# Causal score groups of a two-block transformer kernel: a bank laid out in three blocks, the mask behind the scores, one maximum per token tile

## The chip, the cores and the metric

The kernel runs on one core of one Trainium2 chip. The metric is the device time of one execution in microseconds (us). The kernel before takes 2225.98 us, the median of three runs (2224.84 to 2226.51). The profiled execution took 2227.1 us, and the trace spans 2225.3 us of it.

## The reference

Two transformer blocks run over 256 tokens (two token tiles of 128) with 1024 channels. Only three attentions of the first block are causal and bear on this change. `T` is 256 and `dh` is 64.

```
# layer 0, even_mixer
fox_attention:  s = q.k * dh**-0.5 + (c[query] - c[key])     # c = cumsum(log_f) per head, 8 heads
                p = softmax(where(key <= query, s, -inf));  o = p @ v
nsa_attention:  8 heads, three softmaxes each:
                compressed keys (15 of them, mask by block end), selected keys, window keys
                # with T = 256 selected and window are plain causal attention over the 256 keys
# layer 1, diff_mixer
diff_attention: a1 = softmax(causal(q1.k1 * scale));  a2 = softmax(causal(q2.k2 * scale))
                o = (a1 - lam * a2) @ v                      # 8 heads
```

With two query tiles, the key tile 1 lies wholly in the future for query tile 0. So of the four 128x128 score blocks of a head, one is never used, two are diagonal and one is free of masking.

## The kernel before

All matrix products run on TensorE (PE). The weights are split into a rounded part and a rest: ScalarE (ACT) makes `w_hi` (line 484), VectorE (DVE) makes `w_lo` (line 472), and PE multiplies three products per block (lines 643 to 645). Most of the time goes there.

`attention(groups, pT, ...)` runs a list of groups. A group is two score matrices, j = 0 and 1, each in one PSUM bank of 128 x 512 fp32. There are 20 causal groups: 4 of the fox heads (with `decay`), 8 of the selected and window heads, and 8 of the diff heads. Four groups of compressed keys (15 keys wide) have the mask `SHORT`, and the memory and neighbourhood attentions have no mask matmul. For each group the engines do this:

- `scores` (PE): the mask, an identity `bf_ident` times a bf16 table, starts both banks (line 895, 512 columns each). Fox groups add `decay` (line 900, 512 columns each, a broadcast over both token tiles). Then come four products of queries and keys (line 905), of 128 keys for token tile 0 and 256 for token tile 1. The first three write with the layout `view(i, j)`: two tiles of 256 columns.
- `maxed` (DVE): one reduction of 128x512 to 128x2 per bank (line 938). Columns 128 to 255 belong to the block that is never used, and hold only mask and decay.
- `exped` (ACT): exponentials from the bank (line 968), `normed` (DVE, lines 989 to 1004), `turned` (PE, transposes of line 1019), `copied` (ACT line 1032 and DVE line 1038), `summed` (PE, lines 1063 and 1069).

The loop at the end of `attention` sets the order by hand: each engine has one queue in program order and waits on semaphores. Between the steps, `fill` puts pieces of other work into the queues: matrix products of the same stage and, on ACT and DVE, the splitting of the next weights. In the fox groups five pieces stand at each of two places, in the first diff groups three. The queue of pieces runs dry before the last selected, window and diff groups.

At the start, `masks` (line 1658) casts the bf16 mask table and `sum_log_f` (lines 1829 to 1837) makes `c3`, the three bf16 parts of the negative cumulated log forget gate.

## Time and profile before

| what | value |
|---|---|
| median of 3 runs | 2225.98 us (2224.84 to 2226.51) |
| profiled execution | 2227.1 us, span 2225.3 us |
| PE busy | 2087.3 us (94%) |
| DVE busy | 1260.5 us (57%) |
| ACT busy | 1035.6 us (47%) |
| mean granted TensorE clock | 0.963 |
| fox, selected and window groups | about 65 to 206 us from the start |
| diff groups | about 495 to 567 us from the start |

Busy PE time is modelled from starts, and pipelined matmuls overlap; so the price of a matmul is read here from the starts of neighbours. An idle time in brackets is the engine's own, before that instruction, with what ended it.

### The profile page before, as it was taken

What the parts mean: (1) busy time and instruction counts of PE and PEld (TensorE: products, weight loads), DVE (VectorE), ACT (ScalarE), POOL (GpSimd) and SP (SyncE); (2) the same over time, 40 slices, a digit from 0 to 9 for tenths busy, and PEclk for the clock granted to TensorE, in tenths of its full rate; (3) what the DMA queues carried; (4) which work ended last, traced back from release to release, by engine and by line L of the source; (5) the groups of instructions that cost most, each with busy time, mean ns of one, the idle gap of its engine ahead of it and who ended that gap; (6) DMA issues with size and microseconds to landing.
All of it is one profiled execution on the core that took longest, in us unless ns stands there. A gap on an engine that the chain in (4) does not pass through costs nothing.

```text
span 2225.3 us, 26765 instructions
## 1 busy us (share of the span) xinstructions
PE 2087.3 (94%) x9932; PEld 1694.5 (76%) x9932; DVE 1260.5 (57%) x1822; ACT 1035.6 (47%) x1635; POOL 140.3 (6%) x148
## 2 busy tenths in 40 slices
PE   6989799999799999999988989999999989899999
PEld 6865688877678878887767678888888767677887
DVE  4646654577655555555755655555455666655544
ACT  5544643455454454444553435445344445444443
POOL 0000100000000000002120100000000311110000
PEclk9978999999989999999889799999999999999999
DMA  7420465553345555555532345555555453434552
GB/s 261 149 90 28 134 204 189 189 180 105 95 142 189 189 168 192 188 189 159 171 105 66 129 146 175 189 189 172 188 189 170 131 179 100 142 107 158 189 189 95
DMA packets 247640, 346.12 MB, mean 156 GB/s; under 512 B 28180, under 2 KB 177496, under 8 KB 247512
## 3 DMA queue, kind: packets, MB, share of 16 engines
q1 hardware_dynamic: 246680, 342.92, 47.6%
q0 software_dynamic: 544, 1.29, 0.3%
q8 instruction: 81, 1.33, 0.2%
q14 instruction: 47, 0.39, 0.0%
q10 hardware_dynamic: 288, 0.21, 0.0%
HBM read 343.32 MB, written 2.33 MB: 155 GB/s over the span
## 4 chain that ended last, share of the span: by engine, by line
PE 43%; issue 6%; DVE 2%; ACT 1%; POOL 1%; DVEq 0%; ACTq 0%; POOLq 0%
PE bank L643 13%; PE bank L645 13%; PE bank L644 13%; PE bank L1210 1%; POOL o_buf L2347 1%; PE bank L578 1%; DVE w_lo L472 1%; PE bank L905 1%; PE bank L2672 0%; PE bank L2678 0%; ACT h_hi L1351 0%; PE bank L1069 0%; PE bank L2629 0%; PE bank L1019 0%; ACT w_hi L484 0%
## 5 line engine op out<-in xcount | busy, mean ns | idle before, releaser
L472 DVE TENSOR_TENSOR w_lo<-raw,w_hi 128x2048 fp32r<-128x2048 f32 (+5 forms) x480 | 739.9, 1561 | 402.7 <-ACT w_hi L484 402.2
L643 PE MATMUL bank<-w_hi,h_hi 128*128 128x512 f32 (+4 forms) x1936 | 768.3, 397 | 55.9 <-issue 16.6
L645 PE MATMUL bank<-w_hi,h_lo 128*128 128x512 f32 (+4 forms) x1936 | 752.9, 389 | 0.0
L644 PE MATMUL bank<-w_lo,h_hi 128*128 128x512 f32 (+4 forms) x1936 | 751.9, 388 | 0.0
L484 ACT CAST w_hi<-raw 128x2048 fp32r<-128x2048 f32 (+5 forms) x480 | 618.3, 1315 | 261.8 <-PE bank L645 260.6
L643 PEld LDWEIGHTS bank<-w_hi,h_hi 128*128 128x128 f32 x1936 | 372.1, 192 | 140.2 <-issue 20.7
L645 PEld LDWEIGHTS bank<-w_hi,h_lo 128*128 128x128 f32 x1936 | 371.0, 192 | 72.7
L644 PEld LDWEIGHTS bank<-w_lo,h_hi 128*128 128x128 f32 x1936 | 373.0, 193 | 67.1
L643 PE MATMUL bank<-w_hi,ff_hi 128*128 128x512 f32 x528 | 206.1, 390 | 0.0
L645 PE MATMUL bank<-w_hi,ff_lo 128*128 128x512 f32 x528 | 205.6, 389 | 0.0
L644 PE MATMUL bank<-w_lo,ff_hi 128*128 128x512 f32 x528 | 205.5, 389 | 0.0
L1189 ACT ACTIVATE ff_silu<-bank,rs 128x256 f32<-128x256 f32 x132 | 56.2, 473 | 206.0 <-PE bank L645 206.0
L1221 ACT CAST ff_hi<-bank 128x512 fp32r<-128x512 f32 x66 | 38.7, 587 | 226.9 <-PE bank L1210 226.9
L643 PEld LDWEIGHTS bank<-w_hi,ff_hi 128*128 128x128 f32 x528 | 99.1, 188 | 21.0 <-DVE ff_lo L1226 0.7
L645 PEld LDWEIGHTS bank<-w_hi,ff_lo 128*128 128x128 f32 x528 | 99.1, 188 | 20.7
L644 PEld LDWEIGHTS bank<-w_lo,ff_hi 128*128 128x128 f32 x528 | 99.2, 188 | 20.3
L1226 DVE TENSOR_TENSOR ff_lo<-bank,ff_hi 128x512 fp32r<-128x512 f32 x66 | 45.6, 690 | 121.5 <-ACT ff_hi L1221 121.5
L1198 DVE SCALAR_TENSOR_TENSOR ff_hid<-bank,rs,ff_silu 128x256 f32<-128x256 f32 x132 | 58.5, 480 | 92.2 <-ACT ff_silu L1189 92.2
L785 POOL TENSOR_TENSOR rs<-rs,const 128x1 f32<-128x1 f32 (+3 forms) x39 | 39.6, 1016 | 1006.8 <-DVE rs L780 915.6
L1351 ACT ACTIVATE h_hi<-bank,cols 128x128 fp32r<-128x128 f32 x192 | 52.2, 389 | 40.9 <-PE bank L1334 40.9
L905 PE MATMUL bank<-kT,qT 64*128 64x256 f32 (+2 forms) x320 | 64.2, 448 | 6.1 <-DVE w_lo L472 2.2
L768 ACT ACTIVATE z<-bank,rs 128x512 f32<-128x512 f32 (+5 forms) x35 | 21.9, 626 | 92.6 <-PE bank L645 92.5
(267 smaller groups left out, 1630.0 us busy)
## 6 DMA issues: line engine op xcount, KB each, us to landing
raw<-in_ffn_w SPq DMA_DIRECT2D x176, 512.0 KB, 4.5
raw<-in_w_in SPq DMA_DIRECT2D x52, 1024.0 KB, 5.4
raw<-in_ffn_w SPq DMA_DIRECT2D x44, 1024.0 KB, 4.9
raw<-in_ffn_wg SPq DMA_DIRECT2D x44, 512.0 KB, 4.0
raw<-in_ffn_wu SPq DMA_DIRECT2D x44, 512.0 KB, 5.0
raw<-in_ffn_wd SPq DMA_DIRECT2D x22, 1024.0 KB, 4.8
raw<-in_od_w_in SPq DMA_DIRECT2D x12, 1024.0 KB, 5.1
raw<-in_w_out SPq DMA_DIRECT2D x8, 1024.0 KB, 5.1
```

What stands on the lines that cost most here:

```text
L472: dve.tensor_tensor(lo_[:, cs], raw_[:, cs], hi[:, cs].bitcast(F32), ALU.subtract).then_inc(*dve_did.up())
L484: act.copy(hi[:, cs], raw_[:, cs]).then_inc(*act_did.up())
L643: pe.matmul(out, x_hi, u.hi[:, k, cols_], start=start, stop=False)
L644: pe.matmul(out, x_hi, u.lo[:, k, cols_], start=False, stop=False)
L645: return pe.matmul(out, x_lo, u.hi[:, k, cols_], start=False, stop=stop)
L785: pool.tensor_tensor(dst, dst, C("minus_half")[:, 0:n], ALU.pow).then_inc(*pool_did.up())
L905: mm = pe.matmul(view(i, j)[:, tt, 0:g["n"][tt]], l, r, start=(m == 0 and not masked), stop=(m == len(pairs) - 1), skip_group_check=True)
L1189: act.activation(ff_silu[:, c % 2, tt, :], bank.t[:, 0:FF_CHUNK], ACT.Silu, scale=r(tt)).then_inc(*act_did.up())
L1198: dve.scalar_tensor_tensor(ff_hid[:, c % 2, tt, :], bank.t[:, FF_CHUNK:2 * FF_CHUNK], r(tt), ff_silu[:, c % 2, tt, :], ALU.mult, ALU.mult) ...
L1221: act.copy(ff_hi[:, c % 2, :, :], ps).then_inc(*act_did.up())
L1226: dve.tensor_tensor(ff_lo[:, c % 2, :, :], ps, ff_hi[:, c % 2, :, :].bitcast(F32), ALU.subtract).then_inc(*dve_did.up())
L1351: act.activation(h_hi[:, k0 + b, ts_], bank.t[:, b * P:(b + 1) * P], ACT.Copy, scale=gains[b]).then_inc(*act_did.up())
```

## The change

In the 20 causal groups the order on PE is turned round and the bank is laid out anew. Token tile 0 has only its 128 live columns, at 128 to 255; token tile 1 has columns 256 to 511. So columns 0 to 127 are not written. The products of queries and keys come first (token tile 0 starts the bank), then decay over the 384 columns 128 to 511, and last the mask on the diagonal blocks alone (columns 128 to 255 and 384 to 511, 256 columns). The maximum is taken per token tile, over 128 and 256 columns. The mask table shrinks to 128x128 and is read through a broadcast; a second copy of `c3`, `c3_short`, holds the 128 columns of tile 0 ahead of the 256 of tile 1. Groups with the mask `SHORT` get the new order, but keep their layout and their single reduction.

```diff
+        c3_short = sb("c3_short", [PARTS_C, P + T], BF16)
-        bf_causal = sb("bf_causal", [P, TT * T], BF16)
+        bf_causal = sb("bf_causal", [P, P], BF16)
...
+            def tile(i, j, tt):
+                n = groups[i]["n"]
+                at = (T - n[0], T)[tt] if n[0] == P else tt * T
+                return st[i]["banks"][j].t[:, at:at + n[tt]]
+
+            def diagonal(i, j):
+                return view(i, j)[:, :, P:T]
...
-                    if masked:
-                        for j in range(2):
-                            pe.matmul(view(i, j)[:, :, 0:g["mask"].shape[2]], bf_ident[:, :], g["mask"],
-                                      start=True, stop=False, skip_group_check=True)
-                    if g.get("decay"):
-                        for j in range(2):
-                            l, r = g["decay"](j)
-                            pe.matmul(view(i, j), l, r, start=False, stop=False, skip_group_check=True)
                     for tt in range(TT):
                         for j in range(2):
                             pairs = g["qk"](j, tt)
                             for m, (l, r) in enumerate(pairs):
-                                mm = pe.matmul(view(i, j)[:, tt, 0:g["n"][tt]], l, r, start=(m == 0 and not masked),
-                                               stop=(m == len(pairs) - 1), skip_group_check=True)
+                                mm = pe.matmul(tile(i, j, tt), l, r, start=(m == 0 and (tt == 0 or not masked)), stop=(m == len(pairs) - 1 and not masked),
+                                               skip_group_check=True)
+                    if g.get("decay"):
+                        for j in range(2):
+                            l, r = g["decay"](j)
+                            pe.matmul(st[i]["banks"][j].t[:, P:2 * T], l, r, start=False, stop=False, skip_group_check=True)
+                    if masked:
+                        for j in range(2):
+                            w = g["mask"].shape[2]
+                            mm = pe.matmul(diagonal(i, j) if w == P else view(i, j)[:, :, 0:w], bf_ident[:, :], g["mask"],
+                                           start=False, stop=True, skip_group_check=True)
                     mm.then_inc(*pe_did.up())
...
-                            dve.tensor_reduce(peak, view(i, j)[:, :, 0:nmax], AX.X, ALU.max,
-                                              negate=True).then_inc(*dve_did.up())
+                            if g["n"][0] == g["n"][1]:
+                                dve.tensor_reduce(peak, view(i, j)[:, :, 0:nmax], AX.X, ALU.max,
+                                                  negate=True).then_inc(*dve_did.up())
+                            else:
+                                for tt in range(TT):
+                                    dve.tensor_reduce(peak[:, tt:tt + 1], tile(i, j, tt), AX.X, ALU.max,
+                                                      negate=True).then_inc(*dve_did.up())
...
-                            act.activation(p, p if g.get("bias") else view(i, j)[:, tt, 0:n], ACT.Exp,
+                            act.activation(p, p if g.get("bias") else tile(i, j, tt), ACT.Exp,
...
-                dve.tensor_copy(bf_causal[:, :], causal).then_inc(*dve_did.up())
+                dve.tensor_copy(bf_causal[:, :], causal[:, 0:P]).then_inc(*dve_did.up())
...
+                    dve.wait_ge(*dve_did.now())
+                    dve.tensor_copy(c3_short[:, 0:P], c3[:, 0:P]).then_inc(*dve_did.up())
+                    dve.tensor_copy(c3_short[:, P:P + T], c3[:, :]).then_inc(*dve_did.up())
```

On PE, the third fox group of the program, between two pieces of the projection, stands so before (`bf_causal` is the mask, `c_86` is `c3`, the size is that of the output):

```order
L645 MATMUL bank<-w_hi,h_lo 128x434
L880 UNCONDITIONAL_BRANCH
L895 MATMUL bank<-bf_causal,bf_ident 128x512 x2
L900 MATMUL bank<-c_86,c_row 128x512 x2
L905 MATMUL bank<-kT,qT 128x128 x2
L905 MATMUL bank<-kT,qT 128x256 x2
L663 UNCONDITIONAL_BRANCH
L643 MATMUL bank<-w_hi,h_hi 128x434
```

and so with the change, where `c_short` is `c3_short`:

```order
L646 MATMUL bank<-w_hi,h_lo 128x434
L889 UNCONDITIONAL_BRANCH
L906 MATMUL bank<-kT,qT 128x128 x2
L906 MATMUL bank<-kT,qT 128x256 x2
L911 MATMUL bank<-c_short,c_row 128x384 x2
L915 MATMUL bank<-bf_causal,bf_ident 128x2x128 x2
L664 UNCONDITIONAL_BRANCH
L644 MATMUL bank<-w_hi,h_hi 128x434
```

The mask has moved from the head to the end of the group and from 512 to 256 columns per bank, and decay from 512 to 384; the four products and the neighbours on both sides are as they were.

On DVE, in the selected and window groups, the maximum of one group stands between the weight split and the rest of other groups; before:

```order
L472 TENSOR_TENSOR w_lo<-raw,w_hi 128x512
L916 UNCONDITIONAL_BRANCH
L938 TENSOR_REDUCE jobstat<-bank 128x2
L916 UNCONDITIONAL_BRANCH
L938 TENSOR_REDUCE jobstat<-bank 128x2
L1035 UNCONDITIONAL_BRANCH
L1038 COPY gain<-bank 128x384
```

and with the change:

```order
L473 TENSOR_TENSOR w_lo<-raw,w_hi 128x512
L926 UNCONDITIONAL_BRANCH
L953 TENSOR_REDUCE jobstat<-bank 128x1 x2
L926 UNCONDITIONAL_BRANCH
L953 TENSOR_REDUCE jobstat<-bank 128x1 x2
L1050 UNCONDITIONAL_BRANCH
L1053 COPY gain<-bank 128x384
```

Each reduction of a bank has become two, at the same place in the queue.

At the start, DVE makes the decay table ahead of a copy of the turned queries; with the change:

```order
L1846 SCALAR_TENSOR_TENSOR c_rest<-bank,c_86 72x256
L1850 CAST c_86<-c_rest 8x256 x2
L1852 TENSOR_TENSOR c_86<-c_rest,c_86 8x256
L1855 COPY c_short<-c_86 72x128
L1856 COPY c_short<-c_86 72x256
L586 UNCONDITIONAL_BRANCH
L594 TENSOR_SCALAR qT<-bank 128x512
```

The two copies into `c_short` are new; before, the branch to the copy of the queries follows the third row at once.

## Rows read from the trace of the kernel before

**Rows 1.** The page: busy time of the engines, and the chain's shares.

```profile
PE 2087.3 (94%) x9932; PEld 1694.5 (76%) x9932; DVE 1260.5 (57%) x1822; ACT 1035.6 (47%) x1635; POOL 140.3 (6%) x148
...
PE 43%; issue 6%; DVE 2%; ACT 1%; POOL 1%; DVEq 0%; ACTq 0%; POOLq 0%
```

**Rows 2.** Stretches: length, PE, PEld, DVE, ACT, POOL busy, clock, DMA share, GB/s.

```profile
62.00:95.00 33.00, 31.25 (x176) 25.47 (x175) 18.77 (x36) 15.19 (x45) 0.00 (x0) 1.00 0.48 151
95.00:121.00 26.00, 22.92 (x134) 19.08 (x132) 20.99 (x53) 19.39 (x45) 2.83 (x12) 1.00 0.52 163
121.00:157.00 36.00, 33.49 (x185) 26.36 (x186) 13.65 (x36) 11.14 (x25) 0.00 (x0) 0.76 0.26 88
157.00:206.00 49.00, 41.57 (x267) 25.44 (x265) 33.30 (x125) 26.04 (x111) 0.00 (x0) 0.77 0.04 12
495.00:536.00 41.00, 40.52 (x212) 31.42 (x212) 27.07 (x60) 23.90 (x65) 0.00 (x0) 1.00 0.45 149
536.00:543.00 7.00, 6.52 (x42) 5.09 (x42) 4.31 (x12) 2.39 (x6) 0.00 (x0) 1.00 0.15 30
543.00:567.00 24.00, 18.28 (x142) 14.65 (x141) 19.91 (x56) 15.60 (x54) 1.65 (x1) 1.00 0.04 16
```

**Rows 3.** Timeline of PE, one fox group: start, length, engine, line, operation.

```profile
74.56 0.36 PE L645 MATMUL bank<-w_hi,h_lo 128*128 128x434 f32 x1
74.76 0.60 PE L895 MATMUL bank<-bf_causal,bf_ident 128*128 128x512 bf16 x2
75.20 0.60 PE L900 MATMUL bank<-c,c_row 72*128 72x512 bf16 x2
75.73 0.93 PE L905 MATMUL bank<-kT,qT 64*128 64x128 f32 x8
76.59 0.46 PE L643 MATMUL bank<-w_hi,h_hi 128*128 128x434 f32 x1
76.89 0.36 PE L644 MATMUL bank<-w_lo,h_hi 128*128 128x434 f32 x1
```

**Rows 4.** Timeline, start of the kernel: mask table, decay table, and PE behind them.

```profile
33.24 0.43 DVE L1658 CAST bf_causal<-const 128x512 bf16<-128x512 f32 x1
33.59 0.17 DVE L1659 CAST bf_short<-const 128x30 bf16<-128x30 f32 x1
...
42.48 0.44 PE L643 MATMUL bank<-w_hi,h_hi 128*128 128x386 f32 x1 [2.90 <-DVE w_lo L472]
...
57.85 0.42 DVE L1837 TENSOR_TENSOR c<-c_rest,c 8x256 bf16<-8x256 f32 x1
...
62.23 1.97 DVE L472 TENSOR_TENSOR w_lo<-raw,w_hi 128x1736 fp32r<-128x1736 f32 x1 [0.71 <-ACT w_hi L484]
```

**Rows 5.** Timeline, between the fox groups and the first selected group.

```profile
104.72 0.88 DVE L634 SCALAR_TENSOR_TENSOR h_lo<-bank,cols,h_hi 128x256 fp32r<-128x256 f32 x2 [1.08 <-ACT h_hi L618]
...
121.62 0.71 PE L895 MATMUL bank<-bf_causal,bf_ident 128*128 128x512 bf16 x2 [3.24 <-DVE w_lo L472]
```

**Rows 6.** Timeline, a selected group at the lower clock, and the maximum behind it.

```profile
187.59 1.06 PE L895 MATMUL bank<-bf_causal,bf_ident 128*128 128x512 bf16 x2
188.58 1.65 PE L905 MATMUL bank<-kT,qT 64*128 64x128 f32 x8
...
190.28 1.29 DVE L938 TENSOR_REDUCE jobstat<-bank 128x2 f32<-128x512 f32 x2 [0.37 <-PE bank L905]
```

**Rows 7.** Groups on DVE in 169 to 190.2 us: count, busy us, mean ns, idle before.

```profile
L938 DVE TENSOR_REDUCE jobstat<-bank 128x2 f32<-128x512 f32 x8 | 5.1, 684 | 0.0
...
L938 DVE TENSOR_REDUCE jobstat<-bank 128x2 f32<-128x30 f32 x4 | 0.7, 183 | 0.0
```

**Rows 8.** Stretches in which DVE hardly pauses.

```profile
169.00:190.20 21.20, 18.74 (x138) 10.94 (x134) 18.80 (x66) 13.88 (x60) 0.00 (x0) 0.84 0.09 26
543.30:559.50 16.20, 12.87 (x100) 9.94 (x100) 14.47 (x42) 11.86 (x45) 1.65 (x1) 1.00 0.04 15
```

**Rows 9.** Timeline of DVE, the step into the last diff groups.

```profile
542.14 1.29 DVE L472 TENSOR_TENSOR w_lo<-raw,w_hi 128x512 fp32r<-128x512 f32 x2 [2.42 <-ACT w_hi L484]
543.35 1.28 DVE L938 TENSOR_REDUCE jobstat<-bank 128x2 f32<-128x512 f32 x2
```

More of the change, by code:

```diff
@@ L1657, in _ @@
                 dve.wait_ge(*more_landed.now())
-                dve.tensor_copy(bf_causal[:, :], causal).then_inc(*dve_did.up())
+                dve.tensor_copy(bf_causal[:, :], causal[:, 0:P]).then_inc(*dve_did.up())
                 dve.tensor_copy(bf_short[:, 0:TT * NC], C("cmp")).then_inc(*dve_did.up())
-        CAUSAL = bf_causal[:, :].rearrange("p (t k) -> p t k", t=TT)
+        CAUSAL = bf_causal[:, :].unsqueeze(1).broadcast_to([P, TT, P])
         SHORT = bf_short[:, 0:TT * NC].rearrange("p (t k) -> p t k", t=TT)
@@ L2056, in decay @@
                 def decay(j, hp=hp):
-                    return (c_row[:, 2 * hp + j:2 * hp + j + 1].broadcast_to([PARTS_C, P]),
-                            c3[:, :].unsqueeze(1).broadcast_to([PARTS_C, TT, T]))
+                    return c_row[:, 2 * hp + j:2 * hp + j + 1].broadcast_to([PARTS_C, P]), c3_short[:, :]
                 at = EV["fv"] + 2 * hp * HD
```

## The prediction

> **What bounds the kernel now.** I read the page first. PE is busy for 94% of the span, and in the chain of work that ended last nearly all that has an engine's name is PE [rows 1]. That chain is broken near the middle of the program, so for the attention stages I went on to busy time by stretches and to the timeline. The reader is to see in the stretches that the 20 causal groups lie in three kinds of stage [rows 2]. In 62 to 95 us (the four fox groups) and 495 to 543 us (the first five diff groups) PE is busy for 31.25 of 33 and for 47.0 of 48 us at the full clock: what PE is spared there, the stage is spared. In 121 to 157 us (the first two selected and window groups) PE is busy for 33.5 of 36 us at a mean granted clock of 0.76, so it is the bound at a worse rate. In 157 to 206 us (the other six) and 543 to 567 us (the last three diff groups), where the side work has run dry, PE pauses, and DVE is the one without a pause: 18.80 of 21.20 us and 14.47 of 16.20 us [rows 8]; its waits there are those of one small DVE operation for the one before it. There a shorter PE step brings little, and a shorter DVE step counts.
>
> The sum is made against the profiled execution, 2227.1 us, which is 1.1 us over the median of the runs, 2226.0 us.
>
> **PE, the price of a column.** In a fox group the mask's two matmuls start at 74.76 and decay's at 75.20: 0.44 us for 1024 columns, 0.22 us per matmul [rows 3]. The new mask has half the columns: 0.22 us less per group. Decay goes from 1024 to 768 columns: a quarter of 0.44, 0.11 us less. So a fox group on PE gets 0.33 us shorter, another causal group 0.22 us. At the lower clock (1.2 instead of 2.4 GHz) the same mask and the switch to the products take 0.99 us [rows 6] against 0.53 us for the equally long decay step at full clock [rows 3]: there the saving is 0.43 us.
>
> **PE, the new order.** Decay to the products takes 0.53 us where mask to decay takes 0.44, and the first projection matmul behind the products takes 0.30 where a 434-column one takes 0.20 [rows 3]: each change between full-height matmuls and the 64-row products costs about 0.1 us. Before, a group has two such changes (into the products behind mask or decay, out of them into the next work). After, it has two as well (into them from the previous work, out of them into decay or mask). I take zero, between 0.1 us lost and 0.1 us gained per group; over the eleven groups in which PE decides, that is 1.1 us either way. What the products wait for (queries, keys, banks) is what the mask ahead of them waited for, since all waits stand before the first matmul. The maximum still waits for the last matmul, now a mask.
>
> **DVE, the maximum.** A reduction of 512 columns takes 684 ns, one of 30 takes 183 [rows 7], so a column costs 1.04 ns and 128 and 256 columns cost about 285 and 418 ns. Two in a row take 1.29 us [rows 6], so the second starts 0.60 us after the first, and some 80 ns of each lie under its neighbour. If that holds for the short ones, a bank costs 0.205 + 0.338 = 0.54 us instead of 0.60, and a group 0.12 us less. If nothing overlapped, a bank would cost 0.70 us and a group 0.2 us more. I take the first, since pairs of the same instruction show the overlap.
>
> The Trainium skill speaks against this term ("VectorE: DVE Perf Modes", the section on the TRN2 errata): a fixed latency, 120 cycles of 0.96 GHz for a PSUM source, is paid by each instruction and exposed between instructions, so splitting one operation pays it twice. By that a bank goes from 658 to 650 ns only, the DVE term vanishes, and the whole sum below is some 1 us smaller. The trace agrees that a fixed part exists (183 ns for 30 columns), but shows 80 ns of it hidden.
>
> **The start.** The cast of the mask table (0.43 us for 512 columns [rows 4]) becomes one of 128 columns; between the 0.17 us of the 30-column cast beside it and 0.43, in proportion, 0.23. DVE goes from there through the log forget gate to the weight split on which PE waits 2.90 us at 42.48 [rows 4], so 0.2 us are gained. The two copies into the new decay table and the wait ahead of them are added behind 57.85. Each lies between the 0.17 us of 30 columns and the 0.42 us of 256 columns of fp32 input [rows 4], both between 0.34 and 0.84; I take 0.5 us for the two with the wait, since their input has half the bytes. The operations queued behind them are the copy of the queries and a weight split; the next split starts at 62.23 after DVE sat idle for 0.71 us waiting for ACT [rows 4], and that idle time hides them, but for 0.1 us at the upper end. Without that cover they would cost 0.5 us.
>
> **The sum by stage.**
> - Start: 0.2 us.
> - Fox: four groups by 0.33, 1.3 us. Does it survive? At 121.62 PE has sat idle for 3.24 us until a DVE operation [rows 5]. DVE has worked without a pause from 104.72, and there it had waited for ACT [rows 5], which rounds what PE has just transposed behind a projection. So the whole DVE stretch moves forward with PE, and the 3.24 us stay as long.
> - First two selected and window groups: PE decides, at a clock between the two; the mean of 0.22 and 0.43 for each, 0.65 us.
> - The other six: PE's saving is mostly hidden under DVE. Four maxima lie in 169 to 190.2 us (eight reductions [rows 7]), 0.48 us; at 190.28 DVE waits 0.37 us for the group whose mask ran at the lower clock [rows 6], and that group saves 0.43, so 0.37 goes; the last maximum gives 0.12. Together 0.97 us.
> - First five diff groups: 5 by 0.22, 1.1 us. At 542.14 DVE had been idle for 2.42 us for a weight cast that follows PE [rows 9], so this reaches DVE.
> - Last diff groups: four maxima from 543.35 on [rows 9] in a stretch that DVE fills [rows 8], 0.48 us.
>
> That is 4.7 us: 2222.4 us for the profiled execution, 2221.3 us for the median. Behind the attentions nothing gives it back that I can see: weights are long landed (a DMA share of 0.04 in the last stretch of either attention [rows 2]).
>
> **Rivals.**
> The two short reductions cost what the long one costs, or more. For it: the fixed part of a reduction, 183 ns at 30 columns [rows 7], is paid twice. Against it: the overlap in pairs [rows 6]. Of the sum 1.1 us go (nine maxima), which gives 2222.4 us; with nothing overlapped another 1.8 us go, 2224.2 us.
>
> The fox saving is swallowed ahead of the selected groups. For it: PE waits 3.24 us for DVE there, and DVE and ACT are busy for 21 and 19.4 of 26 us [rows 2, 5]. Against it: the wait at 104.72. The sum loses 1.3 us: 2222.6 us.
>
> The clock falls in the last diff groups, and the kernel gets slower. The masks are the part of a causal group that fills the whole array with dense work, and the change takes half of them away just where PE already pauses. For it: in 157 to 206 us, where PE is busy for 41.6 of 49 us, the granted clock is 0.77 in the mean [rows 2]. Against it: in 543 to 567 us the clock is 1.00 though PE is busy for 18.3 of 24 us only, and at half clock PE fills up, after which it has risen again. PE's 12.87 us in 543.3 to 559.5 [rows 8] would take 25.7, 9.5 us more than the stretch has now; 2221.3 + 9.5 is 2230.8 us. It decides the sign from the point where 4.7 us are lost, which is a mean clock below about 0.7 there; a single short fall would cost some 2 to 3 us and leave 2224 us.
> The Trainium skill ("TensorE: Matmul & The Clock Gate", Part 1) has the throttled clock as the default, which activity releases; by that, taking activity away is a risk, and the rows at 0.77 agree.
>
> **How the numbers follow.** About 0.2%, 4.5 us, is what a measurement of this kernel can tell from no change, and my sum stands just past it. The forecast as worked out, within 1.3 us, has a chance of 0.58; the costlier reductions 0.17; the swallowed fox saving 0.13; a single short fall of the clock 0.08; the fall that makes it slower 0.04. Of the forecast's 0.58 some 0.46 lie beyond 4.5 us; all of the next three lie within. So faster is 0.48, same 0.48, slower 0.04. The range goes from 2218.8 (the forecast with 1.1 us gained by the new order and 1.4 us by stretches at the lower clock that end sooner) to 2224.4 us (the rivals on the same side); outside it lies mainly the fall of the clock.
>
> **What would show it.** Masks at 0.11 us apart at full clock, in groups 0.22 and 0.33 us shorter from first matmul to next work; pairs of reductions that take 0.54 us per bank; the first selected group starting some 1.5 us sooner, the first matmul after the selected and window groups 3.1 us sooner than before, and the diff stage 1.6 us shorter. The forecast is wrong if the changes into and out of the products cost more than 0.1 us over before, if the clock in 121 to 206 or in 543 to 567 us moves by more than 0.05, or if the reductions take 0.6 us per bank or more.

## The result, and the profile after

The kernel with the change takes 2211.31 us, the median of eight executions (2209.82 to 2223.3), against 2226.10 us of the kernel before (eight, 2223.58 to 2229.21). The ratio is 0.9935, 95% interval 0.9921 to 0.995: 14.8 us less, where 4.7 were forecast, and below the range of 2218.8 to 2224.4. The sign was right and the size was not.

The profiled execution of the kernel after is its longest, 2223.3 us with a span of 2221.4, and the seven others lie between 2209.8 and 2213.6. So this profile alone can't show where 14.8 us went; a second one, of an execution of 2216.51 us, stands beside it below (`after_third`, the same kernel, run again with the experiments).

The page of the kernel after, busy time and shares of the chain; they answer to [rows 1]:

```profile
PE 2079.4 (94%) x9932; PEld 1694.0 (76%) x9932; DVE 1255.7 (57%) x1864; ACT 1035.3 (47%) x1635; POOL 142.0 (6%) x148
...
PE 80%; issue 7%; DVE 7%; ACT 4%; POOL 2%; DMA 0%; ACTq 0%; DVEq 0%; POOLq 0%
```

PE is 8 us less busy with the same number of matmuls, and DVE, with 42 instructions more, 5 us less. PE is still the bound.

The same matmuls of the projections can be found in every trace. The table cuts the program at eight of their starts (in the kernel before at 68.69, 210.46, 498.14, 639.27, 1252.33, 1276.94, 1955.71 and 1978.63 us) and gives the lengths between them in us; `after_late23` is an experiment below.

| stage, by its time in the kernel before | before | after | after_third | after_late23 |
|---|---|---|---|---|
| start, first fox groups: 0 to 69 | 68.69 | 70.96 | 70.84 | 67.77 |
| fox, selected, window groups: to 210 | 141.77 | 136.70 | 136.67 | 136.40 |
| rest of layer 0: to 498 | 287.68 | 287.56 | 287.61 | 287.12 |
| diff groups and what follows them: to 639 | 141.13 | 138.91 | 138.90 | 140.93 |
| layer 1, and second block up to its scores: to 1252 | 613.06 | 612.30 | 612.29 | 616.81 |
| scores of the memory attention, layer 0: to 1277 | 24.61 | 16.77 | 16.80 | 24.63 |
| to 1956 | 678.77 | 679.92 | 682.72 | 681.72 |
| scores of the memory attention, layer 1: to 1979 | 22.92 | 32.13 | 22.63 | 22.63 |
| rest | 246.62 | 246.18 | 246.19 | 246.16 |
| span | 2225.25 | 2221.43 | 2214.65 | 2224.17 |

Up to 639 us, where all that the change touches lies, the kernel after is 5.1 us shorter (639.27 against 634.13). That is near the 4.7 of the sum, but not part by part: the start is 2.3 us longer, the next stage 5.1 and the one with the diff groups 2.2 us shorter. The other large differences, 7.8 us less and 9.2 us more, lie in two stretches of the memory attention in the second block, which the change does not touch. These are the timelines of PE at the two stretches, start, length and the idle time before in brackets; in the kernel before:

```profile
1256.30 16.48 PE L905 MATMUL bank<-kT,qT 128*128 128x256 f32 x32 [0.96 <-DVE w_lo L472]
...
1959.92 10.08 PE L905 MATMUL bank<-kT,qT 128*128 128x256 f32 x32 [1.21 <-DVE w_lo L472]
```

and in the kernel after:

```profile
1250.34 10.08 PE L906 MATMUL bank<-kT,qT 128*128 128x256 f32 x32 [0.92 <-ACT w_hi L485]
...
1947.31 16.83 PE L906 MATMUL bank<-kT,qT 128*128 128x256 f32 x32 [1.20 <-DVE w_lo L473]
```

The work is the same and the pauses ahead of it are alike (0.96 and 0.92 us, 1.21 and 1.20 us), but the length is 10.1 or 16.5 to 16.8 us. The stretches with their granted clock (the last number but two) of the kernel before:

```profile
127.30:166.30 39.00, 35.02 (x184) 27.58 (x183) 12.35 (x36) 14.33 (x36) 0.00 (x0) 0.74 0.24 81
166.30:210.50 44.20, 38.86 (x246) 23.66 (x245) 31.66 (x117) 23.22 (x101) 0.00 (x0) 0.77 0.05 13
498.10:566.60 68.50, 62.21 (x374) 49.52 (x373) 50.05 (x125) 39.54 (x118) 1.65 (x1) 1.00 0.27 85
1256.30:1272.80 16.50, 16.50 (x33) 7.24 (x33) 2.21 (x5) 4.01 (x10) 0.00 (x0) 0.57 0.19 66
1959.90:1970.00 10.10, 10.08 (x33) 4.79 (x33) 2.22 (x5) 4.02 (x10) 0.00 (x0) 1.00 0.32 104
```

and of the kernel after, the same five places:

```profile
128.60:164.50 35.90, 31.55 (x183) 25.39 (x183) 11.62 (x37) 14.15 (x36) 0.00 (x0) 0.81 0.26 88
164.50:207.70 43.20, 38.32 (x247) 23.23 (x246) 31.05 (x131) 23.41 (x101) 0.00 (x0) 0.77 0.04 13
495.20:563.30 68.10, 62.19 (x375) 51.15 (x373) 49.49 (x139) 39.89 (x120) 1.65 (x1) 0.97 0.26 86
1250.30:1260.40 10.10, 10.06 (x33) 4.79 (x33) 2.22 (x5) 4.05 (x10) 0.00 (x0) 1.00 0.30 106
1947.30:1963.80 16.50, 16.49 (x32) 7.32 (x32) 2.22 (x5) 4.01 (x10) 0.00 (x0) 0.56 0.18 64
```

A long score stretch at 0.57 lasts 16.5 us, one at 1.00 lasts 10.1. PE is busy throughout in both. The 0.57 is a mean over both levels of the clock: the longer stretch too is entered at the full clock, and 2.3 us into it the clock falls to 0.50 (1.2 GHz) and stays there to its end. The kernel before, from 15 us ahead of its longer stretch:

```profile
1241.60:1248.30 6.70, 5.06 (x16) 4.10 (x17) 6.56 (x11) 1.09 (x2) 1.66 (x1) 0.50 0.00 0
1248.50:1256.30 7.80, 6.84 (x39) 5.53 (x38) 5.84 (x11) 3.58 (x8) 4.51 (x2) 1.00 0.36 134
1256.30:1258.50 2.20, 2.20 (x8) 1.16 (x8) 0.00 (x0) 1.21 (x1) 0.00 (x0) 1.00 0.79 252
1258.70:1272.80 14.10, 14.10 (x26) 6.08 (x25) 2.21 (x5) 2.80 (x9) 0.00 (x0) 0.50 0.08 31
```

So 6.4 and 6.7 us hang on the two stretches (and 1.4 and 2.5 us more on what stands beside them), and each of the two took 10.1 us in one kernel and more in the other.

The question for the experiments was thus: is the change worth the 4.7 us of the sum, and does the rest come from the clock in places that it doesn't touch; and if so, by chance or because of the change?

### The profile page after: what moved, and what is told of

It reads as the page before. It is cut to its first block, busy times and chain, and to the rows that moved or that the text cites. A ratio compares the mean times of both kernels' runs of the same rounds, so it can differ in the third digit from the quotient of the medians.

```text
span 2221.4 us, 26807 instructions
## 1 busy us (share of the span) xinstructions
PE 2079.4 (94%) x9932; PEld 1694.0 (76%) x9932; DVE 1255.7 (57%) x1864; ACT 1035.3 (47%) x1635; POOL 142.0 (6%) x148
## 3 DMA queue, kind: packets, MB, share of 16 engines
HBM read 343.32 MB, written 2.33 MB: 156 GB/s over the span
## 4 chain that ended last, share of the span: by engine, by line
PE 80%; issue 7%; DVE 7%; ACT 4%; POOL 2%; DMA 0%; ACTq 0%; DVEq 0%; POOLq 0%
PE bank L644 24%; PE bank L646 24%; PE bank L645 24%; DVE w_lo L473 2%; PE bank L1225 1%; PE bank L1034 1%; ACT h_hi L1366 1%; PE bank L579 1%; PE bank L906 1%; PE bank L1084 1%; ACT w_hi L485 1%; POOL o_buf L2364 1%; ACT probs L983 1%; PE bank L1349 0%; PE bank L1975 0%
## 5 line engine op out<-in xcount | busy, mean ns | idle before, releaser
L644 PE MATMUL bank<-w_hi,h_hi 128*128 128x512 f32 (+4 forms) x1936 | 767.4, 396 | 59.5 <-issue 16.5
```

The source lines that it names most:

```text
L644: pe.matmul(out, x_hi, u.hi[:, k, cols_], start=start, stop=False)
```

## The experiments

Medians of each kernel, and the kernel before on the same chip beside it:

| run | median us (range, executions) | before there | ratio (95%) |
|---|---|---|---|
| before_again | 2227.1 (2222.91 to 2236.42, 12) | 2227.99 | 0.9996 (0.9979 to 1.0012) |
| after_again | 2219.5 (2211.28 to 2230.28, 12) | 2227.99 | 0.9966 (0.9944 to 0.9988) |
| max_alone | 2221.46 (2218.96 to 2230.64, 12) | 2227.99 | 0.9975 (0.9957 to 0.9993) |
| columns_alone | 2219.55 (2209.42 to 2229.12, 12) | 2227.99 | 0.9960 (0.994 to 0.998) |
| before_block1 | 825.64 (822.73 to 827.9, 4) | | |
| after_block1 | 821.2 (819.03 to 821.61, 5) | | |
| before_warm | 2221.07 (2216.14 to 2222.58, 7) | 2225.74 | 0.9967 (0.9954 to 0.998) |
| after_warm | 2215.36 (2212.27 to 2216.8, 5) | 2225.74 | 0.9945 (0.9932 to 0.9959) |
| before_late8 | 2226.12 (2216.61 to 2232.52, 12) | 2226.24 | 0.9993 (0.9979 to 1.0008) |
| before_late16 | 2230.81 (2226.45 to 2242.61, 12) | 2226.24 | 1.0025 (1.0011 to 1.0039) |
| after_warm_two | 2211.48 (2208.81 to 2214.42, 5) | 2226.24 | 0.9930 (0.9919 to 0.9942) |
| after_third | 2212.82 (2209.57 to 2220.96, 6) | 2226.24 | 0.9941 (0.9925 to 0.9957) |
| after_late8 | 2223.52 (2216.8 to 2224.88, 12) | 2227.49 | 0.9981 (0.9969 to 0.9993) |
| after_late23 | 2226.4 (2218.0 to 2228.16, 12) | 2227.49 | 0.9992 (0.998 to 1.0003) |
| after_warm_late8 | 2212.16 (2211.49 to 2213.97, 6) | 2227.49 | 0.9931 (0.9917 to 0.9946) |

### Both kernels again, and each half of the change alone

`before_again` and `after_again` are the two kernels unchanged. `max_alone` is the kernel before with the new maximum only (here and below, `...` marks code left out):

```diff
-dve.tensor_reduce(peak, view(i, j)[:, :, 0:nmax], AX.X, ALU.max, negate=True)
...
+for tt in range(TT):
+    dve.tensor_reduce(peak[:, tt:tt + 1], view(i, j)[:, tt, 0:g["n"][tt]], AX.X, ALU.max, negate=True)
...
```

`columns_alone` is the change with one reduction of 512 elements per bank, over two overlapping windows of 256 columns, in place of the two short ones.

> The kernel before once more, for a second trace of it and the mean clock of each run. Theory A (the causal groups got about 5 us shorter, the other 10 us are two long runs of fp32 matmuls near 1256 and 1960 us from the start, which before met the 1.2 GHz clock in one of two cases and after do so in none): 2226 us, and in this trace again one of the two score stretches takes 16.5 us and the other about 10. Rival B (the score stretches are a matter of chance in each run, and the runs of before shown so far were unlucky): some runs near 2216 us, with both stretches at 10 us. Rival C (the whole gain of 15 us lies in the causal stages, and the profiled run of the change was an odd one): 2226 us, and both score stretches as in the runs of the change.

> The change once more, for a trace of one of its usual runs of 2211 us. Theory A: 2211 us, the causal stages up to 567 us 4 to 5 us shorter than before, both score stretches near 1250 and 1950 us at about 10 us each. Rival B: runs spread between 2211 and 2222 us in about the same shares as those of before, 10 us lower by luck alone. Rival C: the causal stages are 12 to 15 us shorter than before.

> The kernel before with the maximum alone taken per token tile (two reductions of 128 and 256 columns per bank in place of one of 512); masks, decay, layout and order as before. Prediction's step: 0.12 us per group on DVE in about nine groups, 1.1 us less, 2225 us. The rival of the dear short reductions: no change to 2 us more, 2226 to 2228 us. Theory A with the clock: any shift upstream of the score stretches may also flip one of them, so 2215 us is open as well; rival C has no jump here.

> The change with one reduction per bank of as many elements as before: 2 x 256 columns in two overlapping windows of 256 that start at columns 128 and 256. (The maximum of token tile 0 is then taken over 128 columns of tile 1 as well, so it is too large for some rows.) Masks, decay and order as in the change. Prediction's step: PE's share of the sum alone, 3.5 us less than before in the causal stages. Theory A: the two score stretches then run as they do in the change, about 2212 us; if the jump hangs on the exact shift, 2222 us. Rival C: in proportion, some 10 us less.

The kernel before repeats itself (ratio 0.9996). The gain of the change came out smaller than in the first comparison, 0.9966, and its executions spread over 19 us. In the profiles of both, which are the longest of their executions, both long score stretches meet the fall of the clock (16.58 and 17.06 us in `before_again`, 16.86 and 16.76 in `after_again`). So the theory that the kernel after meets it in neither is wrong; either kernel can meet any mix. At this same mix the two spans are 2234.57 and 2228.41 us, 6.2 us apart. Each half alone is faster than before, by 0.25% and 0.4%, and the two together by 0.34%: the halves don't add up, so their medians are not the sizes of the halves. No theory had named 2221.5 us for the one or 2219.6 for the other. What the halves do to the stages is read from the stretches. In `max_alone` (the two stages from 127 to 210 us):

```profile
127.50:164.50 37.00, 32.43 (x182) 25.68 (x183) 11.60 (x37) 14.18 (x36) 0.00 (x0) 0.77 0.26 85
164.50:203.50 39.00, 32.51 (x243) 20.54 (x245) 31.20 (x131) 23.39 (x101) 0.00 (x0) 0.96 0.05 15
```

and in `columns_alone`:

```profile
126.80:162.80 36.00, 31.30 (x183) 24.84 (x183) 12.22 (x36) 14.26 (x36) 0.00 (x0) 0.82 0.27 88
162.80:207.10 44.30, 38.78 (x245) 23.35 (x244) 31.72 (x117) 23.46 (x101) 0.00 (x0) 0.77 0.04 13
```

In the second stage the clock is 0.77 before, after and in `columns_alone`. There PE's columns alone bring nothing (44.3 us against 44.2 before), and with the short reductions it is 43.2 us. That is the DVE-bound stage of the prediction. `max_alone` met a clock of 0.96 there in its profiled execution, and 5 us went with it; one profile can't say how often.

### The first block alone

The second block is left out of both kernels (its loops run over no layers), and with it the memory attention.

> The kernel before without its second block (the output is then that of the first block), so that the two fp32 score stretches near 1256 and 1960 us are left out of the time. It is the base for the next run; every theory: about 1050 us, and a narrower spread than the 20 us of the whole program, since half of the stretches in which the granted clock differs from run to run are gone.

> The change without the second block. Theory A now (what the change itself does is about the sum of the prediction, the rest of the measured 8 to 15 us is the granted clock of stretches behind it that the change doesn't touch): 4 to 6 us less than the first block of before. Rival B (the causal stages themselves gain far more than the sum says, since the clock in 121 to 166 us is higher with the shorter groups): 7 to 9 us less. Rival C (nothing but chance): the same as before within 2 us.

The time expected for this base, about 1050 us, was wrong: the first block ends earlier, at 825.64 us. The difference is 4.4 us by medians, 825.64 against 821.2. The executions spread over 5.2 and 2.6 us, and the two ranges don't meet. Without the second block the change is worth what the sum said.

### Holding the clock over the pause ahead of the long scores

PE pauses for about 1 us ahead of each long score stretch (0.96 and 1.21 us in the rows above). Six matmuls of 128x512 bf16, whose result is overwritten, were put into the pause, in both kernels:

```diff
+if i == 0 and g["scale"] is None:
+    for _d in range(6):
+        pe.matmul(s["banks"][0].t[:, :], bf_ident[:, :], bf_causal[:, :], start=True, stop=True, ...)
```

> The kernel before with six bf16 matmuls of 512 columns added on PE just before each of the two long fp32 score stretches of the second block (their result is overwritten), in the place where PE otherwise stands still for about 1 us. If that pause is what drops the clock: both stretches at about 10 us in the trace, the slow clusters near 2229 and 2237 us gone, median 2219 to 2221 us. If the stretch itself (fp32 products) lets the clock fall: no change, 2228 us with the same clusters, plus up to 1 us for the added matmuls.

> The change with the same six matmuls ahead of the two fp32 score stretches. If the pause drops the clock: 2212 to 2215 us with little spread, and the distance to the kernel before with the same addition is that of the first block alone. Theory A: a distance of 4 to 6 us; rival B: 7 to 9 us. If the pause is not the cause: spread from 2211 to 2230 us as without them.

The first stretch of `before_warm`, on PE's timeline (the trace has five of the six matmuls):

```profile
1257.40 1.24 PE L886 MATMUL bank<-bf_causal,bf_ident 128*128 128x512 bf16 x5
1258.48 10.01 PE L909 MATMUL bank<-kT,qT 128*128 128x256 f32 x32
```

Both stretches run at full clock in the profiles of both kernels, and the executions spread over 6.4 and 4.5 us. The kernel before gains 4.7 us by it. Between the two kernels 5.7 us are left by medians, 4.8 by means: again the size of the sum. So the two stretches are what lifted the first comparison over it.

### What follows, shifted by 1.8, 3.5 and 5.1 us

Matmuls of the same kind stand now in the middle of the FFN of layer 1 of the first block (639 to 818 us), where PE is busy without a pause. They were put in only to bring all that follows to a later time. Here 8, elsewhere 16 or 23:

```diff
+if c == 4 and k0 == 0 and turn.get("late") and 0 in tiles:
...
+    for _d in range(8):
+        pe.matmul(pair[0][0].t[:, :], bf_ident[:, :], bf_causal[:, :], start=True, stop=True, ...)
```

First in the kernel before, with the change once more beside it:

> The kernel before, with 8 more matmuls of 128x512 bf16 on PE (0.22 us each by the rows of the mask, 1.8 us together) in the middle of the FFN of layer 1 of the first block, where PE is busy without a pause; they only shift what follows, and their result is overwritten. Theory 1 (it is settled by chance at each execution whether the long fp32 score stretches of the memory attention run at the low clock): the median is 1 to 2.5 us over that of before on the same chip, with about the same spread. Theory 2 (the place in time at which a stretch is reached decides, so that any shift of some 2 us, the change's among them, makes another mix): the median lies more than 3 us off before + 1.8, in either direction, and the share of executions under 2222 us differs from that of before.

> As the one before, with 16 such matmuls, 3.5 us. Theory 1: 2.5 to 4.5 us over the median of before. Theory 2: another mix than both before and the shift by 1.8 us, so that the three medians, less 0, 1.8 and 3.5 us, differ among themselves by 3 us or more.

> The change once more, beside the shifted kernels on the same chip. If its lower odds of a score stretch at the low clock are its own, its ratio to before is 0.9935 to 0.9966, as in the two comparisons so far, that is 7.5 to 14.5 us less. If they were luck on top of the 4.7 us of the sum, it is 0.9975 to 0.998, 4.4 to 5.7 us less.

The change gave 0.9941 here, 13.4 us less, nearly as in the first comparison; with the 8.5 us of `after_again` on another chip that makes three comparisons, all over the sum. Of the shifts, the first cost nothing where it should have cost 1.8 us, the second 4.6 where it should have cost 3.5. Less the shift, the three medians are 2226.2, 2224.3 and 2227.3: 3.0 us apart, at the very bound between the two theories. The spread tells more: 10.7 us for the kernel before, 15.9 and 16.2 with the shifts. In the profile of `before_late8` PE's timeline has the first stretch at full clock:

```profile
1260.68 10.08 PE L905 MATMUL bank<-kT,qT 128*128 128x256 f32 x32 [1.08 <-ACT w_hi L484]
```

and in that of `before_late16` at the low one:

```profile
1256.98 16.57 PE L905 MATMUL bank<-kT,qT 128*128 128x256 f32 x32 [1.04 <-DVE w_lo L472]
```

So the same was done to the changed kernel, among others with a shift meant to take back all that it has gained by that place:

> The change with 8 more matmuls of 128x512 bf16 (1.8 us) on PE in the middle of the FFN of layer 1 of the first block; they only shift what follows. If the place in time at which a stretch is reached settles the granted clock behind, the change loses its good mix here: the median is over the change's own by 4 us or more (2217 us or more where the change has 2213). If the odds belong to the change and not to the place, the median is 1 to 2.5 us over the change's own (2214 to 2216 us).

> The change with 23 such matmuls there, 5.1 us: as much as the change had gained by that place (634.1 us from the start to it in two of its profiles, 639.3 us before), so that all that follows stands again where it stands in the kernel before. If the place settles the clock, what follows takes as long as before and the time is that of the kernel before: ratio 0.999 to 1.001. If the odds are the change's own, the time is the change's own plus 5.1 us, ratio 0.996 to 0.9975.

> The change with the six matmuls ahead of each long fp32 score stretch and the 8 that only shift. In both theories the long score stretches are now at the full clock wherever they are reached, so that the shift should cost its own 1.8 us over the change with the six (2215.4 us), 2216 to 2218.5 us, with a spread of some 5 us only. If the median moves by over 4 us or the spread is as wide as that of the change alone (11 to 19 us), other stretches take part as much as these.

With 23 matmuls added, 5.1 us of work, the whole kernel takes 2226.4 us, ratio 0.9992 (0.998 to 1.0003): expected for the place, 0.999 to 1.001; expected for odds of the change's own, 0.996 to 0.9975. So what the change gains beyond the sum is not bound to the changed instructions. With 8 matmuls, 1.8 us, the change loses 10.7 us against the median of `after_third`, on the same chip. With the six matmuls in the pauses besides, it stays at 2212.16 us, with a spread of 2.5 us, so the long score stretches are where the 8 take effect. (2216 to 2218.5 us had been expected, from the 2215.36 us of `after_warm` on another chip.) PE's timeline at the first stretch in `after_late8`:

```profile
1249.66 16.47 PE L906 MATMUL bank<-kT,qT 128*128 128x256 f32 x32 [1.00 <-DVE w_lo L473]
```

and in `after_warm_late8`:

```profile
1248.19 1.47 PE L895 MATMUL bank<-bf_causal,bf_ident 128*128 128x512 bf16 x6
1249.49 10.01 PE L910 MATMUL bank<-kT,qT 128*128 128x256 f32 x32
```

The two kernels reach the stretch within 0.2 us of each other, and differ only in what PE does in the 1.3 us ahead of it: 16.47 against 10.01 us.

That it is the place in time is not shown by this, for two reasons. The stretches did not come to stand where they were meant to: `after_late23` reaches the first one at 1253.03 us, the kernel before at 1256.30, and `after_late8` reaches it 0.6 us ahead of `after_third`, not 1.8 behind. Their start differs: up to the first matmul of the table (68.69 us in the kernel before) the three profiles of the kernel after take 70.8 to 71.0 us and the five of it with added matmuls 67.3 to 67.8, though all that was added stands behind that matmul. Why is open. And the added matmuls may act on the clock by themselves: no run shifts what follows in another way.

The time since the first instruction doesn't settle the clock. `after_third` has the stretch at full clock almost where `after_late8` has it at the low one:

```profile
1250.23 10.08 PE L906 MATMUL bank<-kT,qT 128*128 128x256 f32 x32 [0.92 <-ACT w_hi L485]
```

What sorts the stretches is how long before them the clock rose last. Ahead of each of the 22 in the eleven profiles without matmuls in the pause, the granted clock is at 0.50 for a while and back at 1.00 some 8 us before the stretch, as in the four rows above. The nine that begin 7.43 to 7.68 us after this rise stay at the full clock (`after_third`, rise at 1242.56 us, 7.67 us); in eleven of the thirteen that begin 7.93 to 8.63 us after it the clock falls (`after_late8`, rise at 1241.73 us, 7.93 us; the kernel before 7.94), and only in two, at 8.41 and 8.44, it doesn't. So a quarter of a microsecond lies between 7.68, where the clock still holds, and 7.93, where it falls. No run sets this interval by itself; it is an order found in the traces, not a tested cause.

### Holding the clock ahead of the selected groups too

`after_warm_two` has the six matmuls, and 12 more in the pause of 3.24 us ahead of the first selected group.

> The change with the six short bf16 matmuls ahead of each long fp32 score stretch, and 12 more in the pause of 3.24 us that PE makes ahead of the first selected group [its place is 121 us]. If what PE does in the pause settles the clock of the groups behind it, 121 to 157 us loses most of its low clock, and the kernel is 2 to 3 us under the one with six (2215.4 us): 2212 to 2213.5 us, ratio to before 0.993 to 0.9945. If the groups' own small matmuls draw the clock down whatever comes before, it stays at 2215.4 us, or up to 1 us longer where the 12 do not fit into the pause (12 by 0.22 us is 2.6 us at the full clock, 5.1 us at half).

The first theory named 2212 to 2213.5 us and a ratio of 0.993 to 0.9945; measured were 2211.48 and 0.9930. The time is no proof of it, as `after_warm_late8` has 2212.16 us on this chip without the 12, and the trace speaks against it. PE at the pause, in `after_warm_two`:

```profile
115.80 2.76 PE L898 MATMUL bank<-bf_causal,bf_ident 128*128 128x512 bf16 x12
119.10 0.93 PE L913 MATMUL bank<-kT,qT 64*128 64x128 f32 x8 [0.54 <-DVE w_lo L473]
```

The eight products of the first group take 0.93 us, the length they have at full clock in the fox groups, and 1.65 in `after_late8` (the row at 119.53 below). But the clock falls further on. The groups behind it have this row:

```profile
123.00:159.40 36.40, 32.34 (x184) 26.03 (x183) 11.53 (x37) 14.17 (x36) 0.00 (x0) 0.77 0.26 87
```

0.77 where the kernel after has 0.81. From 67.3 to 159.4 us it takes 92.1 us here, 93.1 in `after_late8` and 93.5 in `after_third` between the same matmuls: some 1 us is left of the 2 to 3 expected. On this chip it has the lowest median, 1.3 us under the change, which their ranges don't tell apart (2208.81 to 2214.42, 2209.57 to 2220.96).

## Why the prediction was right about the change and wrong in its number

**The step that failed** is the last one: "That is 4.7 us: 2222.4 us for the profiled execution, 2221.3 us for the median. Behind the attentions nothing gives it back that I can see". It took what lies behind the attentions as fixed, and looked there only for something that gives time back. It wasn't fixed. The row at 1256.30, 16.48 us for 32 matmuls that take 10.08 at 1959.92, stood in the trace of before, and showed that 6.4 us there depend on whether the clock falls in it. The range let clock in only for the groups themselves ("1.4 us by stretches at the lower clock that end sooner"), and ended at 2218.8. A bound of the same kind for the two long stretches would have been 7.8 us down (the row of the table: 24.61 to 16.8) and 9.2 us up, and with 2218.8 less 7.8 would just have held the result.

**The sum came near, its terms less so.** Where both kernels meet the long scores at the same clock, the change is worth 4.4 us (first block alone) and 5.7 us (both held). An estimate from the shifted kernels agrees: 2223.5 less 1.8, against 2227.5, is 5.8 us. The sum said 4.7. The kernels of the experiments, but for the two halves and `after_warm_two`, are up to 639 us the kernel before or the kernel after unaltered, so six profiles of the one and eight of the other can be set side by side there. They take 635.6 to 641.6 us and 631.9 to 634.1, by means 5.9 us less:

| part, by its time in the kernel before | forecast, us less | measured, mean of 6 less mean of 8 |
|---|---|---|
| start: to 60.1 | 0.2 | 0.0 (60.0 to 62.8; 59.8 to 62.3) |
| fox groups: to 103.9 | 1.3 | 1.4 (43.8 to 45.4; 42.1 to 43.7) |
| first two selected and window groups: 114.8 to 166.3 | 0.65 | 2.6 (49.5 to 51.6; 47.8 to 47.9) |
| the other six: to 210.5 | 0.97 | 0.9 (43.9 to 44.2; 43.1 to 43.3) |
| first five diff groups: 470.0 to 540.5 | 1.1 | 1.6 (70.5 to 70.6; 68.9 to 69.0) |
| last three diff groups: to 566.6 | 0.48 | -0.2 (26.1 to 27.1; 25.8 to 26.7) |

Where the change touches nothing, 0.4 us are given back. One term was too small by 2 us and one had the wrong sign; that the total came so near is in part luck.

**PE's columns and the new order.** The fox group of [rows 3] now stands so on PE's timeline:

```profile
77.24 0.36 PE L646 MATMUL bank<-w_hi,h_lo 128*128 128x434 f32 x1
77.53 0.93 PE L906 MATMUL bank<-kT,qT 64*128 64x128 f32 x8
78.39 0.50 PE L911 MATMUL bank<-c_short,c_row 72*128 72x384 bf16 x2
78.73 0.38 PE L915 MATMUL bank<-bf_causal,bf_ident 128*128 128x256 bf16 x2
78.87 0.45 PE L644 MATMUL bank<-w_hi,h_hi 128*128 128x434 f32 x1
79.15 0.36 PE L645 MATMUL bank<-w_lo,h_hi 128*128 128x434 f32 x1
```

From the last projection matmul to the second one behind the group it takes 1.91 us (77.24 to 79.15), and 2.33 before. That is 0.42 us, with 0.33 forecast. Decay takes 0.34 us (78.39 to 78.73), where 0.33 were worked out. The 0.09 us that are left fall to the new order, which was taken as zero between 0.1 lost and 0.1 gained. In the first five diff groups the same is left: 1.57 us are 0.31 per group, with 0.22 forecast.

**Behind the fox groups.** PE waits again 3.24 us for a weight split ahead of the first selected group, to the hundredth; the wait did not take in the saving. In `after_late8`, whose start is not the longer one (67.75 against 68.69 us):

```profile
119.53 1.65 PE L906 MATMUL bank<-kT,qT 64*128 64x128 f32 x8 [3.24 <-DVE w_lo L473]
```

The group starts 2.1 us sooner than in [rows 5], with 1.5 forecast. The rival that the saving is swallowed falls.

**First two selected and window groups.** This term was mis-sized. 0.65 us were forecast at an unchanged clock; the stage is 39.0 us before and 35.9 after, 3.1 less, while its clock rises from 0.74 to 0.81. The prediction named a move of the clock by over 0.05 there as what would make it wrong. From 114.8 to 166.3 us the eight profiles of the kernel after agree within 0.1 us, and the six of before lie at 49.5 to 49.6 or 51.4 to 51.6: 1.6 to 3.7 us less. How much of this is the clock and how much the columns, no run tells.

**The other six.** 0.97 us forecast, 1.0 measured (44.2 to 43.2), at the same 0.77. The reductions, by groups on DVE in 164.5 to 207.7 us of the kernel after (busy, mean ns of one), answer to [rows 7]:

```profile
L953 DVE TENSOR_REDUCE jobstat<-bank 128x1 f32<-128x256 f32 x12 | 5.0, 416 | 0.0
L953 DVE TENSOR_REDUCE jobstat<-bank 128x1 f32<-128x128 f32 x12 | 3.4, 283 | 0.0
```

416 and 283 ns, with 418 and 285 worked out from the slope. Four in a row take 1.15 us in the timeline of DVE in the last diff groups, where two long ones took 1.28 [rows 9]:

```profile
543.67 1.15 DVE L953 TENSOR_REDUCE jobstat<-bank 128x1 f32<-128x128 f32 x4
544.73 0.55 DVE L1053 COPY gain<-bank 128x384 f32<-128x384 f32 x1
```

That is 0.13 us less per group, with 0.12 forecast. So part of a short reduction's fixed time is hidden under its neighbour, and the rival of costlier reductions falls. The prediction weighed against this term what the Trainium skill gives ("VectorE: DVE Perf Modes", the section on the TRN2 errata), 120 cycles of fixed cost in each VectorE operation that reads PSUM; by that the four would take 1.30 us, an estimate from the page's figure, and the term would vanish. The trace doesn't agree: they take 1.15.

**Start.** In `after_late8` PE's wait at the weight split ends at 42.30 us instead of 42.48, 0.18 sooner, with 0.2 forecast. But it ends at 42.4 to 43.7 us in the six profiles of before and at 42.1 to 43.1 in the eight of after, so the term can't be told from the spread. In all three profiles of the kernel after the start is longer than in `before`, by 2.2 to 2.3 us up to the matmul at 68.69. The two new copies, here in `after_late23` on DVE's timeline with the next split that waits:

```profile
58.14 0.19 DVE L1860 COPY c_short<-c 72x128 bf16<-72x128 bf16 x1
58.25 0.22 DVE L1861 COPY c_short<-c 72x256 bf16<-72x256 bf16 x1
...
62.11 1.97 DVE L473 TENSOR_TENSOR w_lo<-raw,w_hi 128x1736 fp32r<-128x1736 f32 x1 [0.63 <-ACT w_hi L485]
```

They take 0.33 us, the lower bound, and the split's idle time covers them (0.71 before, 0.63 now).

**Diff groups, and the rival on the slower side.** 1.58 us were forecast. The first five groups gave 1.57 by themselves. In the last three, up to 566.6 us, the kernel after takes 25.8 us in two of eight profiles, 0.4 less than the usual 26.1 of before, and 26.7 in the other six, where the clock falls for a short time (0.97 in the stage shown above). So the single short fall of the clock, given a chance of 0.08, came in most profiles, and costs 0.9 us and not the 2 to 3 named for it, which no row gave; it came in one of six profiles of before too. The long fall that would have made the kernel slower, 2230.8 us, came in no profile.

**Slips in the working.** By the prediction's own rows, 12.87 us of PE in a stretch of 16.2 that may grow by 4.7, the sign would turn at a mean clock near 0.62, not 0.7. And its working gives a chance of 0.46 to a gain beyond 4.5 us, where it then writes 0.48. Neither touches the forecast.

## What to carry to other kernels

Before a forecast for a whole program is made from one stage, look in the trace for equal work with two durations (here the same 32 matmuls in 16.5 and 10.1 us): each such place is a term of the range in both directions, whatever the change touches. A gain of some us early in the program can come with other clocks in stretches far behind it, and these can be worth more than the gain. To measure the gain itself, cut the rest away, hold those stretches, or compare many profiles up to where the change ends. A shift by added work is a test only if the trace shows that what follows came to stand where it was meant to; here it didn't. Where two halves of a change don't add up, look for the clock before the work.

## What the runs showed of the hardware that was not expected

- A stretch of 32 fp32 matmuls of full height, in which PE never pauses, was entered at the full clock in all 22 cases without matmuls in the pause. In eleven the clock fell 1.6 to 2.3 us into it, with PE busy, and stayed at 0.50 to its end (14.1 us in the row of before): 16.5 to 17.1 us instead of 10.1.
- The pause ahead of it does not settle this: it was 0.96 to 1.39 us where the clock fell and 0.92 to 1.21 us where it held, though it held in all eight behind a pause of 0.92 us. With six bf16 matmuls in the pause, 1.3 us, each of the eight stretches read was at the full clock (both of `before_warm`, `after_warm`, `after_warm_late8` and `after_warm_two`: 16.9 to 17.0 us for the stage at 1252, 22.8 at 1956).
- A kernel with 8 matmuls of 0.22 us added, 560 us ahead of the first of these stretches, has a median 10.7 us higher (2223.52 against 2212.82).
- Twelve such matmuls in a pause of 3.24 us gave the one group right behind it the full clock (0.93 instead of 1.65 us for its products), and not the groups behind that, which are made of many small matmuls and pauses (0.77 in the mean).
